# Twenty modulation chunks go from TensorE in the second mixer to VectorE in the context feed-forward

### What is the reference?

```python
for l in range(DEPTH):
    mod = silu_c @ w_mod[l] + b_mod[l]          # 1024 -> 6144, one row for x
    mod_c = silu_cc @ w_mod[l] + b_mod[l]       # and one for the context
    sh1, sc1, g1, sh2, sc2, g2 = jnp.split(mod[:, None, :], 6, axis=-1)
    ...
    ctx = ctx + cg1 * branch_merge(...)
    x = x + g1 * branch_merge(...)
    x = x + g2 * swiglu_2(modulate(rms_norm(x, norm2[l]), sh2, sc2), w_ffn_in[l], w_ffn_out[l])
    if not last:
        ctx = ctx + cg2 * swiglu_2(modulate(rms_norm(ctx, norm2[l]), csh2, csc2), w_ffn_in[l], w_ffn_out[l])
```

### Which lines change?

Of the 48 chunks of the second modulation layer, 28 (seven column tiles of 512) stay on TensorE in the second mixer; the units of the attention have one chunk in every third unit in place of two in each. The other five column tiles are loaded as ten blocks of 1024 x 256 into the arena, in two halves each, during the first context feed-forward. VectorE multiplies and accumulates each block per partition, 16 operations of 128 x 256 for the two rows, in PSUM; the last operation of each row writes to SBUF. At the end of the feed-forward TensorE sums over the partitions with 20 matmuls, and the result goes through the same turn as before.

```diff
+PE_MOD_TILES = (12, 7)
+LATE_MOD = {"ffn_c0": 1}
+MOD_BLOCKS = 10
     for u in range(2 * MH):
-        plan.modulation(f"mod1_mla{u}", 1, w_mod[1], 2)
+        plan.modulation(f"mod1_mla{u}", 1, w_mod[1], u % 3 == 0)
...
+                def load_mod(part, col):
+                    k = slice(part * KD // 2, (part + 1) * KD // 2)
+                    src = w_mod[LATE_MOD[name]][part * D // 2:(part + 1) * D // 2, bass.ds(col, SEQ)]
+                    sp.dma_start(late_raw[name][:, k, :], src.rearrange("(k p) n -> p k n", p=P)).then_inc(mod_loaded[part], 16)
+                def load_step(i, done, mod_load=lambda part: None):
                     for c in range(GU_CH + DN_CH):
                         j = j0 + GU_CH + c
...
+                        if c in (2, 4):
+                            mod_load(c // 2 - 1)
+                def next_mod(i):
+                    def mod_load(part):
+                        sp.wait_ge(mod_acc, i * 2 * KD + late_no[name] * MOD_BLOCKS * 2 * KD + KD * (part + 1))
+                        load_mod(part, i * SEQ + first_col + SEQ)
+                    return mod_load
...
                     for i in range(FF_STEPS - 1):
                         next(meanwhile, None)
+                        if ahead and i == FF_STEPS - 2:
+                            ahead()
                         hidden(gub, i)
...
+            def mod_blocks(name):
+                raw_mod, base = late_raw[name], late_no[name] * MOD_BLOCKS
+                for d in range(MOD_BLOCKS):
+                    at = 2 * KD * (base + d)
+                    for k in range(KD):
+                        if k % 4 == 0:
+                            dve.wait_ge(mod_loaded[k // 4], 16 * (base + d + 1))
+                        for s in range(2):
+                            acc = modbank[:, SEQ * s:SEQ * s + SEQ]
+                            dst = late_sums[name][d][:, s, :] if k == KD - 1 else acc
+                            c = csilu[:, 2 * k + s:2 * k + s + 1]
+                            if at + 2 * k + s > 1:
+                                dve.wait_ge(mod_acc, at + 2 * k + s - 1)
+                            if k == 0:
+                                ins = v.tensor_scalar(dst, raw_mod[:, k, :], c, None, ALU.mult)
+                            else:
+                                ins = v.scalar_tensor_tensor(out=dst, in0=raw_mod[:, k, :], scalar=c, in1=acc, op0=ALU.mult, op1=ALU.add)
+                            ins.then_inc(mod_acc, 1)
+                    yield
...
+            def mod_add(name):
+                tile0, no = PE_MOD_TILES[LATE_MOD[name]], late_no[name]
+                pe.wait_ge(mod_acc, 2 * KD * MOD_BLOCKS * (no + 1))
+                for d in range(MOD_BLOCKS):
+                    tile, half = divmod(d, 2)
+                    for s in range(2):
+                        strip, r = 32 * (half + 2 * s), 2 * (tile0 + tile) + s
+                        ins = mm(modbank[strip:strip + 32, 0:SEQ], hot[:, 23 - r:55 - r], late_sums[name][d][:, s, :], start=tile == 0,
+                                 stop=d >= MOD_BLOCKS - 2, skip_group_check=True)
+                ins.then_inc(mod_added, 1)
...
                 for pair in pairs:
+                    if pair == 3 and AHEAD.get(name) in LATE_MOD:
+                        pe.wait_ge(mod_ready, 4 * late_no[AHEAD[name]] + 12)
...
                         ins.then_inc(chunk_used, 1)
+                        if name in LATE_MOD:
+                            mod_turn(2 + late_no[name])
...
+                if name in LATE_MOD:
+                    mod_add(name)
                 if ahead:
                     rows_turn(ahead, (0, 1))
                 down(j0 + FF_CH - DN_CH, step=FF_STEPS - 1, last=True)
```

More of the change, by code:

```diff
@@ L241, in build @@
     for u in range(2 * MH):
-        plan.modulation(f"mod1_mla{u}", 1, w_mod[1], 2)
+        plan.modulation(f"mod1_mla{u}", 1, w_mod[1], u % 3 == 0)
     plan.gemm("out1", a["l1_w_out"], [512] * 2, pair=0, k_groups=[range(2, KD), range(0, 2)], modulated={0: each[0]})
     plan.modulation("mod1_norm", 1, w_mod[1], 4)
-    assert plan.mod_taken == [48, 48]
+    assert plan.mod_taken == [4 * tiles for tiles in PE_MOD_TILES]
     plan.ffn("ffn1", a["l1_w_gate"], a["l1_w_up"], a["l1_w_down"])
@@ L281, in build @@
     x_half_at = {n: TT * i for i, n in enumerate(RES[0:4])}
+    late_no = {n: i for i, n in enumerate(LATE_MOD)}
     FIRST_LOWS = 4
@@ L312, in build @@
         sb("line", [P, LINE])
+        hot = sb("hot", [P, 56])
         raw = sb("raw", [P, RING, HALF])
@@ L374, in build @@
         sg1, h1 = view("ff1", TT, GU_W), view("ff1", TT, GU_W)
+        late_raw = {"ffn1": view("ff1", KD, SEQ, at=KEEP + 3456)}
+        sums = view("ff1", MOD_BLOCKS, 2, SEQ)
+        late_sums = {"ffn1": [sums[:, d] for d in range(MOD_BLOCKS)]}
         used["l1"] = KEEP
@@ L419, in build @@
         sg2, h2 = view("b2", TT, GU_W, at=pT_at), view("b2", TT, GU_W, at=pT_at + TT * GU_W)
+        late_raw["ffn_c0"] = view("b2", KD, SEQ, at=2 * TT * D)
+        late_sums["ffn_c0"] = [s.rearrange("p (s n) -> p s n", s=2) for s in
+                               [p2[:, i, :] for i in range(2)] +
+                               [view("b2", 512, at=pT_at + 2 * TT * GU_W + 512 * i) for i in range(2)] +
+                               [Y[:, t, 512 * i:512 * i + 512] for t in range(TT) for i in range(2)] +
+                               [gates[:, 1, D + 512 * i:D + 512 * i + 512] for i in range(2)]]
         bank = [stack.enter_context(nc.psum_tensor(f"bank{i}", [P, 512], F32)) for i in range(8)]
@@ L498, in build @@
         mod_row, mod_tr, mod_ready = sem("mod_row"), sem("mod_tr"), sem("mod_ready")
+        mod_loaded, mod_acc, mod_added = [sem("mod_loaded0"), sem("mod_loaded1")], sem("mod_acc"), sem("mod_added")
         glu_sig, glu_done, rope_done = sem("glu_sig"), sem("glu_done"), sem("rope_done")
@@ L610, in load_ffn @@
                     sp.wait_ge(chunk_used, j0)
-                with sp.Fori(0, FF_STEPS - 1) as i:
+                def load_mod(part, col):
[3 more added lines that the diff above has]
+                def load_step(i, done, mod_load=lambda part: None):
                     for c in range(GU_CH + DN_CH):
                         j = j0 + GU_CH + c
-                        sp.wait_ge(lo_ready, i * RING + plan.split(j - RING + 1))
+                        sp.wait_ge(lo_ready, i * RING + done * RING + plan.split(j - RING + 1))
                         if c < GU_CH:
-                            load_gu(j % RING, gate, up, c, i * GU_W + GU_W)
+                            load_gu(j % RING, gate, up, c, i * GU_W + (done + 1) * GU_W)
                         else:
-                            load_down(j % RING, down, i * GU_W + (c - GU_CH) * P)
+                            load_down(j % RING, down, i * GU_W + done * GU_W + (c - GU_CH) * P)
+                        if c in (2, 4):
[6 more added lines that the diff above has]
+                if name in LATE_MOD:
+                    first_col = 512 * PE_MOD_TILES[LATE_MOD[name]]
+                    load_step(0, 0)
+                    load_step(0, 1, lambda part: load_mod(part, first_col))
+                    with sp.Fori(0, MOD_BLOCKS - 2) as i:
+                        load_step(i, 2, next_mod(i))
+                    for part in range(2):
+                        next_mod(MOD_BLOCKS - 2)(part)
+                else:
+                    with sp.Fori(0, FF_STEPS - 1) as i:
+                        load_step(i, 0)
                 for c in range(DN_CH):
@@ L1492, in _ @@
             step(v.memset(ones[:, :], 1.0))
+            step(v.memset(hot[:, :], 0.0))
             step(v.memset(avg[:, :], 1.0 / CONV_C))
@@ L1495, in _ @@
             step(v.memset(uT[:, :, 0:PAD], 0.0))
+            settle()
+            step(v.memset(hot[:, 23:24], 1.0))
             settle()
@@ L1773, in modulation @@
                     src = modbank[:, 24 * c:24 * c + 24].rearrange("p (n s) -> p n s", s=2)
-                    v.tensor_tensor(mod[:, l, c], src, spread(bm[:, c].unsqueeze(2), 12, 2), ALU.add).then_inc(mod_ready, 1)
+                    n = slice(0, PE_MOD_TILES[l])
+                    v.tensor_tensor(mod[:, l, c, n], src[:, n], spread(bm[:, c].unsqueeze(2), 12, 2)[:, n], ALU.add)\
+                     .then_inc(mod_ready, 1)
                 dve.wait_ge(mod_ready, 4 * l + 4)
+            def mod_blocks(name):
[13 more added lines that the diff above has]
+                                ins = v.tensor_scalar(dst, raw_mod[:, k, :], c, None, ALU.mult)
+                            else:
+                                ins = v.scalar_tensor_tensor(out=dst, in0=raw_mod[:, k, :], scalar=c, in1=acc, op0=ALU.mult, op1=ALU.add)
+                            ins.then_inc(mod_acc, 1)
+                    yield
@@ new lines, in rest_of_mod @@
+            def rest_of_mod(name):
+                l, no = LATE_MOD[name], late_no[name]
+                dve.wait_ge(mod_added, no + 1)
```

(18 more changed lines are left out.)

### Where does the old version spend its time?

How to read it: one execution, slowest core, us unless ns; L and a number is a source line. 1 busy time by engine, 2 the same in 40 slices (tenths; PEclk the granted TensorE clock), 3 DMA queues, 4 the chain that set the end, 5 groups by cost and what they waited for, 6 DMA issues and landing times.

```text
span 1885.0 us, 28057 instructions
## 1 busy us (share of the span) xinstructions
PE 1829.0 (97%) x9434; PEld 1451.7 (77%) x9434; DVE 711.5 (38%) x1327; ACT 939.5 (50%) x1481; POOL 1371.0 (73%) x803
## 2 busy tenths in 40 slices
PE   8998999998999999999999999999999999999997
PEld 6666788775788888677888877778888877778886
DVE  2475533376311144453111546451113745451112
ACT  5556444454644463555444555654445555654443
POOL 5407999535798869667888784578887884578884
PEclk9999999999999999999999999999999999999999
DMA  8787666578765646445665453256665553345652
GB/s 285 262 267 231 195 195 201 179 241 281 259 214 179 198 142 191 133 135 156 211 199 186 154 165 112 90 168 195 206 189 156 162 175 100 101 157 188 190 183 74
DMA packets 246280, 344.23 MB, mean 183 GB/s; under 512 B 20784, under 2 KB 140720, under 8 KB 246192
## 3 DMA queue, kind: packets, MB, share of 16 engines
q1 hardware_dynamic: 244048, 337.06, 56.2%
q10 hardware_dynamic: 2144, 6.03, 1.1%
HBM read 341.96 MB, written 1.05 MB: 182 GB/s over the span
## 4 chain that ended last, share of the span: by engine, by line
PE 88%; DVE 6%; ACT 2%; issue 1%; POOL 1%; DMA 1%; SPq 0%; DVEq 0%; ACTq 0%; POOLq 0%
PE bank L2222 24%; PE bank L2224 24%; PE bank L2223 24%; PE bank L2295 3%; PE bank L2850 2%; PE bank L2877 2%; PE bank L2860 2%; PE bank L2531 2%; PE bank L2274 2%; DVE X L1425 1%; PE bank L2319 0%; ACT wh L738 0%; POOL wl L679 0%; POOL wl L678 0%; ACT xf L822 0%
## 5 line engine op out<-in xcount | busy, mean ns | idle before, releaser
L711 POOL TENSOR_TENSOR wl<-raw,wh 128x1024 fp32r<-128x1024 f32 x300 | 733.5, 2456 | 110.3 <-ACT wh L903 84.4
L2222 PE MATMUL bank<-wh,xh 128*128 128x512 f32 (+2 forms) x1726 | 682.3, 395 | 10.5 <-POOL wl L675 2.8
L2224 PE MATMUL bank<-wl,xh 128*128 128x512 f32 (+2 forms) x1726 | 665.9, 386 | 0.0
L2223 PE MATMUL bank<-wh,xl 128*128 128x512 f32 (+2 forms) x1726 | 665.4, 386 | 0.0
L678 POOL TENSOR_TENSOR wl<-raw,wh 128x512 fp32r<-128x512 f32 (+2 forms) x234 | 316.2, 1351 | 335.7 <-ACT wh L738 335.5
L903 ACT ACTIVATE wh<-raw 128x1024 fp32r<-128x1024 f32 x270 | 286.2, 1061 | 437.1 <-PE bank L2224 422.8
L2222 PEld LDWEIGHTS bank<-wh,xh 128*128 128x128 f32 x1726 | 325.2, 188 | 85.4 <-issue 12.0
L2224 PEld LDWEIGHTS bank<-wl,xh 128*128 128x128 f32 x1726 | 325.2, 188 | 66.4
L2223 PEld LDWEIGHTS bank<-wh,xl 128*128 128x128 f32 x1726 | 325.9, 189 | 59.2
L738 ACT ACTIVATE wh<-raw 128x1024 fp32r<-128x1024 f32 (+2 forms) x268 | 275.8, 1050 | 162.7 <-PE bank L2224 105.8
L679 POOL TENSOR_TENSOR wl<-raw,wh 128x512 fp32r<-128x512 f32 (+2 forms) x234 | 308.2, 1317 | 0.0
(11 more groups left out here) (363 smaller groups left out, 1731.8 us busy)
## 6 DMA issues: line engine op xcount, KB each, us to landing
raw<-in_w_ffn_in SPq DMA_DIRECT2D x264, 256.0 KB, 2.9
raw<-in_w_in SPq DMA_DIRECT2D x224, 256.0 KB, 2.9
raw<-in_w_mod SPq DMA_DIRECT2D x192, 256.0 KB, 3.8
raw<-in_w_ffn_out SPq DMA_DIRECT2D x132, 256.0 KB, 2.8
raw<-in_l_w_gate SPq DMA_DIRECT2D x88, 256.0 KB, 3.6
raw<-in_l_w_up SPq DMA_DIRECT2D x88, 256.0 KB, 4.4
raw<-in_l_w_down SPq DMA_DIRECT2D x88, 256.0 KB, 2.9
raw<-in_l_w_in SPq DMA_DIRECT2D x48, 256.0 KB, 4.4
```

Source lines behind the costliest of these rows:

```text
L711: nc.gpsimd.tensor_tensor(wl[:, s, :], raw[:, s, :], words(wh)[:, s, :], ALU.subtract)\
L2222: mm(dst, x_hi, w_hi, start=first, stop=False, skip_group_check=True)
L2223: mm(dst, x_lo, w_hi, start=False, stop=False, skip_group_check=True)
L2224: return mm(dst, x_hi, w_lo, start=False, stop=last, skip_group_check=True)
```

### What were the times without the change?

| what | value |
|---|---|
| median of three runs | 1885.84 us |
| profiled execution, its span | 1886.78 us, 1885.0 us |
| TensorE matmul busy | 1829.0 us (97%) |
| GpSimd busy | 1371.0 us (73%) |
| ScalarE busy | 939.5 us (50%) |
| VectorE busy | 711.5 us (38%) |
| mean DMA rate | 183 GB/s |
| chain that ended last | TensorE 88%, VectorE 6%, ScalarE 2% |

### What did the forecast say?

TensorE was taken to wait in the second mixer's attention and to be full in the context feed-forward. 1885.8 - 11.5 + 5 = 1879 us, between 1872 and 1889, with chances of 0.68 faster, 0.14 same, 0.18 slower.

### Did it help?

The edit hardly moved the run time (+0.33%).

The changed kernel took 1891.80 us (median of 10 runs, 1889.60 to 1895.91) against 1885.78 us (10 runs): a ratio of 1.0033, 95% interval 1.0023 to 1.0042. It is slower by about 6 us, where 7 us of gain were forecast.

A forecast was written before the change was run, and what follows sets the result against it.

The forecast's parts named there:

- The wait of 8.4 us at the attention's end: End of the second mixer's attention: no matmul on the chain while the last modulation chunk awaits weights; 8.4 us counted as gain.
- forecast gain of 11.5 us: Second mixer's attention: 8.4 us of wait, 1.2 us for its two chunks, 2 us for early projection weights.
- Most chunks inside the attention's units: Attention loop: most of the 20 chunks fill waiting time, so 20 x 0.6 = 12 us was not counted.
- The 2 us for an earlier arrival of the output projection's weights: Output projection after the attention: its weights then arrive early, an estimated gain of 2 us.
- The cost of the late part: Context feed-forward on TensorE: 20 matmuls at 3.1 us, the turn, and 1.5 us of late hidden halves, about 5 us together.
- hidden halves that come late: End of the context feed-forward: late hidden halves on TensorE's path, an estimated 1.5 us.
- strongest way to a slower kernel: Context feed-forward: loads sharing the weights' queue, VectorE's order and GpSimd's tight splits lose 1.5 us per step, giving 1894 us.

### Why was the prediction wrong?

The main cause: the chunks that were taken out of the second mixer's attention did not lengthen it. The attention is paced by the turn of softmax and state-space work through VectorE, ScalarE, GpSimd and a few matmuls of TensorE, and took 43.9 us with the 20 chunks and 43.3 us without; TensorE's waits for ScalarE's softmax weights there rose from 2.4 to 11.7 us. With five VectorE operations of that turn cut from 256 to 32 columns, the attention of the changed kernel fell to 39.3 us. Against the 0.6 us won stand 3.1 us of new matmuls on a TensorE that is full in the context feed-forward, and 1.9 us lost to a lower clock of TensorE right behind the emptied attention.

1. **The wait of 8.4 us at the attention's end was no wait of TensorE. This step failed, and it carried most of the forecast gain of 11.5 us.** The chain of waits named a transfer of modulation weights from 456.43 us for 5.67 us, and the prediction took the 8.4 us between two pieces of TensorE on that chain for idle time. TensorE's own timeline shows it at work in the gap, with the transposes of three more units, five chunks and other products; its idle time for that transfer was 0.22 us. The chain is one path backward: a transfer on it hides what other engines did at the same time. With the chunks gone the last unit's transposes waited for ScalarE's softmax weights instead, and came only 0.6 us sooner.

2. **Most chunks inside the attention's units were rightly not counted as gain.** They filled waiting time: 20 x about 0.5 us of matmuls turned into 9.3 us of longer waits.

3. **The 2 us for an earlier arrival of the output projection's weights did not come.** In the kernel before, TensorE waited 0.61 us for the first split weights of the projection, so hardly more could be won; and with the chunks' transfers gone and matmuls of their shape in the gaps it still waited 0.61 us. In the changed kernel the matmuls ahead of the projection ran at half clock and covered that wait.

4. **The cost of the late part was about right, somewhat high in the trace.** Forecast were 3.1 us for the 20 summing matmuls, a turn, and 1.5 us for hidden halves that come late, 5 us in all; the trace has 2.30 us for the sums, 0.80 for the turn and nothing for the halves. With the late part added and the chunks kept as well, the kernel took 1890.63 us, 4.3 us over the kernel before (interval 2.1 to 6.4).

5. **The danger that was named did not come true.** The prediction's strongest way to a slower kernel was 1.5 us lost in each of ten feed-forward steps, through loads on the weights' queue and GpSimd's splits. GpSimd's split took 2451 ns (2456 before), the DMA engines carried 267 GB/s beside it, and the steps kept their length (the distance between the two traces stayed at 1.0 to 1.1 us throughout). VectorE's 18.9 us of waits for blocks stayed in its slack.

6. **TensorE's clock was left out altogether, a term put at nothing.** With the chunks left out and nothing late in their place, the kernel took 1890.77 us: 4.5 us slower for doing less. In its window of 425 to 480 us TensorE was busy 40.29 us in place of 48.82 and its granted clock was 0.91 in place of 1.00. Over the runs the mean clock was 0.9910 against 0.9945. With matmuls of the chunks' number and shape put into the gaps, on data already in SBUF, it took 1888.58 us at 0.9938. In the changed kernel the stretch from the last unit's transposes to the projection's first modulation chunk took 9.3 us (463.49 to 472.83) in place of 7.5 (462.71 to 470.16), matmuls in it taking up to twice their time. The same stretch took 8.2 to 9.3 us in all three profiled kernels with emptied gaps, and 7.4 to 7.5 us in all five whose gaps held the chunks or such added matmuls. The Trainium skill, in TensorE: Matmul & The Clock Gate, Part 1, says that the gate follows how busy the array has been and that activity releases it; the fall behind an emptied stage and its return with filled gaps agree.

What stays open: the last part of the 6 us, and how much of the total is the clock. In the two profiles 3.2 us arise at the late sums and their turn and 1.3 us net in the attention and right behind it, 4.5 us together. The rest goes at least in part with the clock: the five executions of the changed kernel with a mean clock of 0.993 or more took 1889.60 to 1891.23 us, the other five (0.990 to 0.992) 1892.36 to 1895.91 us. Stretches of low clock also come and go at other stage ends (about 200, 370, 500, 525, 1270 and 1690 us), differently in each execution, which makes single profiles scatter by several microseconds; that the emptied attention brings these on too is not shown. The removal alone (4.5 us) and the late part alone (4.3 us) add up to more than the 6.0 us measured together. Matmuls put into the gaps of the changed kernel won 1.0 us of the total, with overlapping intervals, and the kernel without a late part stayed 1.7 to 2.5 us over the kernel before with its gaps filled.

### What carries over to other kernels?

Before a transfer on the chain of waits is counted as lost time, look at the timeline of the engine that the change is to relieve: only idle time that stands there, and that no other releaser would have filled, can be won. Work that fills an engine's gaps in a stage paced by others is free there; moved to a stage where that engine is full, even its remainder (here 3.1 us of sums and turn) costs its whole length. And matmuls in such gaps also kept TensorE's clock up here, so taking them out can slow what follows (by 1.9 us behind this attention).

### What did the runs show of the hardware?

- The granted clock fell to half (1.2 GHz; 0.50 from 465 to 470 us) at the end of a stage in which TensorE was far from idle: in the changed kernel it was busy 25.56 of the 40 us from 425 to 465 us, with no wait for ScalarE above 2.6 us. Four matmuls then took 1.91 us in place of 1.03. With matmuls without use in the gaps it was busy 34.67 us, and the clock stayed at 1.00.
- VectorE's 160 accumulations in PSUM ran beside GpSimd's splits without slowing them: 483 ns each, GpSimd at 2451 ns as before. The form with one tensor operand took 482 ns, as long as that with two. The Trainium skill, in VectorE: DVE Perf Modes, section Why PSUM operands drop a tier, says that with a PSUM operand fp32 stays at the single rate; the equal times fit this, but no run here has the same operation with SBUF in place of PSUM.
- The DMA engines carried 267 GB/s in the feed-forward (960 to 980 us), up from 183, and TensorE's weights were not late for it.
